# A MoE decoder trunk: token blocks of experts 0 and 1 multiplied out separately, and a narrower wait ahead of the extra block's gate and up loads

### What does this kernel compute?

```python
for layer in range(2):
    hn = _rmsnorm(x, norm_mix[layer], RMS_EPS)
    x = x + mixer(hn)                 # layer 0: RWKV-7 and pooling; layer 1: differential attention
    hn = _rmsnorm(x, norm_ffn[layer], RMS_EPS)
    x = x + _hier_moe(hn, ...)        # 512 tokens x 1024; top 1 of 4 groups, then top 2 of its 8 experts
return _rmsnorm(x, final_norm, RMS_EPS)

def expert_block(args):               # every expert: gate and up 1024 x 512, down 512 x 1024, f32
    xb, e = args
    return (jax.nn.silu(xb @ w_gate[e]) * (xb @ w_up[e])) @ w_down[e]
```

### What was edited?

The product that makes the blocks is split by expert into two of 64 columns each (in the same PSUM places). Block 0 is made where both were made; block 1 is made after expert 0's gate/up product and before the slots are spread over the partitions. That spreading now writes `bank_pair[2]` instead of `bank_pair[3]`. VectorE builds each half of `first_rows` by itself, and ScalarE copies block 1 after expert 0's tanh. In GpSimd's code for the extra blocks, the wait for expert 30's down product is moved behind the issue of the rows, gate and up loads.

```diff
--- before.py
+++ after.py
@@ -998,6 +998,17 @@
             for n in range(NC):
                 out_chunk(1, n)
 
+            def first_blocks(l, e):
+
+                cut = x_sb.rearrange("p i (q c) -> p i c q", c=NC)
+                pe.wait_ge(s_dpc, 2 * l + e + 1)
+                for c in range(NC):
+                    at_ = P * (c % 2) + TB * e
+                    for i in range(NT):
+                        ins = pe.matmul(first_bank(c)[:, at_:at_ + TB], cut[:, i, c, :], first_rows[:, i, TB * e:TB * e + TB], start=(i == 0), stop=(i == NT - 1))
+                    ins.then_inc(s_dp, 1)
+                pe.nop().then_inc(s_xt, 1)
+
             def norm_router(l):
                 n = 1 + 2 * l
                 cut = x_sb.rearrange("p i (q c) -> p i c q", c=NC)
@@ -1047,12 +1058,7 @@
                     ins = pe.matmul(bank(4)[:, 128:160], ones_, hot16[:, i, :], start=(i == 0), stop=(i == 3))
                 ins.then_inc(s_rk, 1)
 
-                pe.wait_ge(s_dpc, l + 1)
-                for c in range(NC):
-                    for i in range(NT):
-                        ins = pe.matmul(first_bank(c)[:, P * (c % 2):P * (c % 2) + P], cut[:, i, c, :], first_rows[:, i, :], start=(i == 0), stop=(i == NT - 1))
-                    ins.then_inc(s_dp, 1)
-                pe.nop().then_inc(s_xt, 2)
+                first_blocks(l, 0)
 
             def block_transposes(par):
                 cut = rows[par].rearrange("p (q c) -> p c q", c=NC)
@@ -1151,6 +1157,7 @@
                     if behind == 2:
                         combine(e - 2, par, (0, 1))
                     if behind == 0:
+                        first_blocks(l, 1)
                         slots_spread()
                     elif not last:
                         transposed(e + 1, 1 - par, n + 1 if par == 1 else n)
@@ -1163,9 +1170,8 @@
                 def slots_spread():
 
                     pe.wait_ge(s_dg, l + 1)
-                    pe.wait_ge(s_xr, B + 2)
                     for half in range(2):
-                        ins = pe.matmul(bank67[:, half, :], K("ones"), slot_diag[:, 512 * half:512 * half + 512], start=True, stop=True)
+                        ins = pe.matmul(bank_pair[2][:, half, :], K("ones"), slot_diag[:, 512 * half:512 * half + 512], start=True, stop=True)
                     ins.then_inc(s_sb, 1)
                     pe.wait_ge(s_slot, 4 * l + 4)
 
@@ -1632,8 +1638,9 @@
                 dve.wait_ge(s_rk, l + 1)
                 own.next(dve.scalar_tensor_tensor(out=key, in0=bank(4)[:, 0:128].rearrange("p (i e) -> p i e", i=NT)[:, :, 0:2], scalar=1.0, in1=hot16[:, :, 0:2], op0=ALU.add, op1=ALU.mult))
                 two = first_rows.rearrange("p i (k s) -> p i k s", k=2)
-                own.next(dve.tensor_tensor(two, K("one_to_64").unsqueeze(1).unsqueeze(1).to_broadcast([P, NT, 2, TB]), key.unsqueeze(3).to_broadcast([P, NT, 2, TB]), ALU.is_equal))
-                dve.tensor_tensor(first_rows, first_rows, over(cols["rstd"], P), ALU.mult).then_inc(s_dpc, 1)
+                for e in range(2):
+                    own.next(dve.tensor_tensor(two[:, :, e, :], K("one_to_64").unsqueeze(1).to_broadcast([P, NT, TB]), key[:, :, e:e + 1].to_broadcast([P, NT, TB]), ALU.is_equal))
+                    dve.tensor_tensor(two[:, :, e, :], two[:, :, e, :], over(cols["rstd"], TB), ALU.mult).then_inc(s_dpc, 1)
                 own.mark(dve.tensor_copy(rank, bank(4)[:, 0:128].rearrange("p (i e) -> p i e", i=NT)))
                 own.next(dve.tensor_copy(cnt, bank(4)[:, 128:160]))
                 own.next(dve.tensor_tensor(edges, cnt.unsqueeze(2).to_broadcast([P, EXPERTS, MORE]), K("block_edges").unsqueeze(1).to_broadcast([P, EXPERTS, MORE]), ALU.is_gt))
@@ -2149,23 +2156,23 @@
                         act.wait_ge(s_cm, 4 * (B + e - 1))
                     expert_rounded(par).then_inc(s_er, 1)
 
-                def first_copies():
-
-                    for par in range(2):
-                        for c in range(NC):
-                            act.wait_ge(s_dp, NC * l + c // 2 * 2 + 2)
-                            at_ = P * (c % 2) + TB * par
-                            ins = act.activation(xT[par][:, c, :], first_bank(c)[:, at_:at_ + TB], ACT.Copy, scale=cols[f"g_ffn{l}"][:, c:c + 1])
-                        ins.then_inc(s_xr, 1)
+                def first_copies(e):
+
+                    for c in range(NC):
+                        act.wait_ge(s_dp, NC * (2 * l + e) + c // 2 * 2 + 2)
+                        at_ = P * (c % 2) + TB * e
+                        ins = act.activation(xT[e][:, c, :], first_bank(c)[:, at_:at_ + TB], ACT.Copy, scale=cols[f"g_ffn{l}"][:, c:c + 1])
+                    ins.then_inc(s_xr, 1)
 
                 def first_step():
 
                     tanh(0, 0)
+                    first_copies(1)
                     act.wait_ge(s_disp, 16 * 2 * NT * (l + 1))
                     load_rows(2)
                     hround(0, 0)
                     act.wait_ge(s_sb, l + 1)
-                    act.activation(slot_row, bank67.rearrange("p a b -> p (a b)"), ACT.Copy).then_inc(s_sfb, 1)
+                    act.activation(slot_row, bank_pair[2].rearrange("p a b -> p (a b)"), ACT.Copy).then_inc(s_sfb, 1)
 
                 def step(e, par, last=False, rows_left=True):
 
@@ -2177,7 +2184,7 @@
                     eround(e - 1, 1 - par)
                     hround(e, par)
 
-                first_copies()
+                first_copies(0)
                 first_step()
                 step(1, 1)
                 step(2, 0)
@@ -2367,7 +2374,6 @@
                 pool.wait_ge(s_slot, 4 * l + 4)
                 pool.wait_ge(s_xt, EXPERTS * (l + 1) - 1)
                 pool.wait_ge(s_up, EXPERTS * (l + 1) - 1)
-                pool.wait_ge(s_down, EXPERTS * (l + 1) - 1)
                 v = s_ov[l]
                 n = pool.value_load(extra_tab[0:1, 0:1], min_val=0, max_val=EXTRA)
                 with pool.If(n > 0):
@@ -2376,6 +2382,7 @@
                         e = pool.value_load(extra_tab[0:1, bass.ds(b + 1, 1)], min_val=0, max_val=EXPERTS - 1)
                         pool.dma_start(slot_w(3), a["moe_w_gate"][l, bass.ds(e, 1)].rearrange("o (p c) n -> (o p) c n", c=NC)).then_inc(v["w"], 16)
                         pool.dma_start(slot_w(4), a["moe_w_up"][l, bass.ds(e, 1)].rearrange("o (p c) n -> (o p) c n", c=NC)).then_inc(v["w"], 16)
+                        pool.wait_ge(s_down, EXPERTS * (l + 1) - 1)
                         pool.dma_start(slot_w(5, 4), a["moe_w_down"][l, bass.ds(e, 1)].rearrange("o (p c) n -> (o p) c n", c=4)).then_inc(v["w_down"], 16)
                         wait_extra(pool, l, "combined", b, NT - 1)
```

### What does the profiler show before the change?

One profiled execution on the slowest core, in us unless ns is written; L12 is line 12 of the kernel. 1 busy time (PEld: TensorE's weight loads), 2 busy tenths in 40 slices (PEclk: granted clock), 3 DMA queues, 4 the chain that ended last, 5 costly groups with the idle time before them and its releaser, 6 DMA issues.

```text
span 1769.8 us, 28828 instructions
## 1 busy us (share of the span) xinstructions
PE 1591.8 (90%) x10878; PEld 898.9 (51%) x10878; DVE 885.0 (50%) x1240; ACT 486.3 (27%) x1316; POOL 168.2 (10%) x186
## 2 busy tenths in 40 slices
PE   6998878979999999999969998897999999999995
PEld 5666777665444333333347774576444434333332
DVE  3364443542555555555553536636255555555564
ACT  4643102232222221122133225533222222221111
POOL 3463221211000000000010000101000000000000
PEclk9998889989999999999979999898999999999997
DMA  8712000359999999999922231015999999999993
GB/s 262 277 51 65 4 4 3 112 202 371 421 421 421 421 422 421 421 422 421 418 73 95 76 115 47 1 48 219 389 421 421 421 421 422 421 421 422 421 381 147
DMA packets 93882, 484.21 MB, mean 274 GB/s; under 512 B 19661, under 2 KB 21197, under 8 KB 43022
## 3 DMA queue, kind: packets, MB, share of 16 engines
q1 hardware_dynamic: 81934, 452.12, 62.9%
q10 hardware_dynamic: 9056, 16.06, 2.4%
q0 software_dynamic: 2816, 14.94, 2.1%
HBM read 460.29 MB, written 22.81 MB: 273 GB/s over the span
## 4 chain that ended last, share of the span: by engine, by line
PE 51%; DMA 34%; DVE 7%; issue 2%; SPq 2%; ACT 2%; POOL 1%; DVEq 0%; POOLq 0%; ACTq 0%; PEldq 0%
DMA second_slot<-in_moe_w_up 33%; PE bank_pair L769 16%; PE bank_pair L1069 12%; PE bank_pair L1083 4%; PE bank_pair L751 4%; PE bank_pair L1091 3%; PE bank_pair L1053 2%; SPq L698 1%; DVE stat L1821 1%; PE bank_pair L1289 1%; PE bank_pair L1062 1%; PE bank_pair L1278 1%; DVE x_sb L1692 1%; PE bank_pair L1309 1%; DVE scratch L1453 1%
## 5 line engine op out<-in xcount | busy, mean ns | idle before, releaser
L1692 DVE SCALAR_TENSOR_TENSOR x_sb<-bank_pair,scratch,x_sb 128x1024 f32<-128x1024 f32 x260 | 321.5, 1278 | 5.3 <-PE bank_pair L1091 2.9
L1069 PE MATMUL bank_pair<-first_slot,scratch 128*64 128x512 f32 x512 | 231.3, 597 | 35.8 <-DMA second_slot<-in_moe_w_up 35.7
L1070 PE MATMUL bank_pair<-shared_scratch,scratch 128*64 128x512 f32 x528 | 239.6, 601 | 0.0
L1069 PE MATMUL bank_pair<-shared_scratch,scratch 128*64 128x512 f32 x496 | 225.4, 601 | 14.0 <-DMA shared_scratch<-in_moe_w_up 10.7
L1070 PE MATMUL bank_pair<-second_slot,scratch 128*64 128x512 f32 x512 | 231.3, 597 | 0.0
L1677 DVE SCALAR_TENSOR_TENSOR small_scratch<-small_scratch,bank_pair 64x512 f32<-64x512 f32 x65 | 44.2, 681 | 365.7 <-ACT small_scratch L2103 365.7
L1091 PE MATMUL bank_pair<-scratch_r 64*128 64x512 f32 x1040 | 188.2, 423 | 9.1 <-DVE x_sb L1692 7.7
L2103 ACT ACTIVATE small_scratch<-bank_pair 64x512 f32<-64x512 f32 x65 | 38.5, 592 | 543.9 <-PE bank_pair L1070 543.9
L1069 PEld LDWEIGHTS bank_pair<-first_slot,scratch 128*64 128x64 f32 x512 | 65.7, 136 | 181.5 <-issue 126.2
L1091 PEld LDWEIGHTS bank_pair<-scratch_r 64*128 64x128 f32 x1040 | 115.8, 191 | 78.6 <-issue 51.8
L1069 PEld LDWEIGHTS bank_pair<-shared_scratch,scratch 128*64 128x64 f32 x496 | 64.1, 137 | 155.4 <-issue 126.5
(11 more groups left out here) (329 smaller groups left out, 2358.6 us busy)
## 6 DMA issues: line engine op xcount, KB each, us to landing
shared_scratch<-in_moe_w_up SPq DMA_DIRECT2D x64, 1024.0 KB, 26.0
shared_scratch<-in_moe_w_down SPq DMA_DIRECT2D x64, 1024.0 KB, 26.0
third_slot<-in_moe_w_down SPq DMA_DIRECT2D x64, 1024.0 KB, 25.9
first_slot<-in_moe_w_gate SPq DMA_DIRECT2D x64, 1024.0 KB, 24.0
second_slot<-in_moe_w_up SPq DMA_DIRECT2D x64, 1024.0 KB, 26.2
shared_scratch<-in_moe_w_gate SPq DMA_DIRECT2D x60, 1024.0 KB, 24.0
scratch<-expert_rows ACTq DMA_DIRECT2D x30, 512.0 KB, 7.9
first_slot<-in_a_w_in SPq DMA_DIRECT2D x16, 512.0 KB, 9.1
```

Of the source, the lines that this page charges most:

```text
L1069: pe.matmul(o_[0:TB, :], xT[par][:, c, :], gate_w[:, c, :], start=(c == 0), stop=(c == NC - 1))
L1070: ins = pe.matmul(o_[TB:2 * TB, :], xT[par][:, c, :], up_w[:, c, :], start=(c == 0), stop=(c == NC - 1))
L1692: return dve.scalar_tensor_tensor(out=x_sb[:, i, :], in0=bank_pair[2 + i % 2].rearrange("p a b -> p (a b)"), scalar=expert_wts[:, i, bass. ...
```

### How fast was the old version?

| | |
|---|---|
| time, median of 3 (lowest to highest) | 1773.51 us (1772.88 to 1777.95) |
| profiled execution: time, span | 1771.41 us, 1769.8 us |
| PE busy | 1591.8 us, 90% |
| DVE / ACT / POOL busy | 50% / 27% / 10% |
| mean granted TensorE clock | 0.955 |
| data moved by DMA | 484.21 MB, mean 274 GB/s |
| chain that ended last, largest part | DMA second_slot<-in_moe_w_up, 33% |
| extra blocks run | none in layer 0, one in layer 1 |

### What happened to the run time?

New time over old: 1.0243, so slower.

The changed kernel takes 1815.9 us (median of 4, 1808.84 to 1821.84) against 1773.2 us for the kernel before (median of 4, 1765.8 to 1777.95): ratio 1.0243, 95% interval 1.019 to 1.0296, so it is about 43 us slower. The profiled execution has 1813.47 us and a span of 1811.8 us, 42.0 us longer than before.

The account below looks back on a forecast made before the run. The prediction took the expert stages as bound by the weight stream. It added 11 us a layer, 22 in all, and 5 us for the extra block's early loads: 1773.5 + 22 + 5 = 1800 us, between 1785 and 1811.

Parts of the forecast that it names:

- The end of a layer moves with every microsecond in which the stream stands still near its start: Expert stages: a stall of the weight stream near a layer's start delays its end; 11 us a layer, 22 in all.
- Each half loads all weights again and takes 11 to 15 us instead of 7.8: Block products: loading strided rows of x_sb sets the pace, so each half takes 11 to 15 us, not 7.8.
- Block 0 alone gives back 1 to 4 us, block 1 adds 11 to 14: Ahead of expert 1's product: block 0 saves 1 to 4 us, block 1 adds 11 to 14 at full clock.
- 0.24 us a record at clock 0.50 and 0.22 at 1.00: Block product before the change: pace a record, 4.29/18 and 5/23, said to hardly follow the clock.
- About 2 us of loads still queued soften this: Weight stream at 420.58: about 2 us of queued loads, an estimate, soften the 8 to 14 us delay of expert 1's product.
- Sharing costs expert 31 part of the 10 us, 5 us: End of the kernel: the extra block's early 4 MB take 10 us at 421 GB/s, costing expert 31's up weights 5 us.
- The extra block gains little: End of the kernel: earlier loads help the extra block little, since weights weren't what it waited for.
- The strongest way to the other side: Block products: 64 columns cost half, 7.8 us, extra loads fit in free time, ending at 1772; faster 0.04.

### Why the prediction had the direction right and the size wrong

**The main cause, as measured.** The kernel is 43 us slower (42.0 us in the profiled spans) because the weight stream of each layer starts later, 18.4 us in layer 0 and 19.0 in layer 1, counted from the start of the first block product to the issue of expert 3's first load (29.9 us before, 48.3 and 48.9 after). That load is the start of SyncE's steady stream of expert weights, which goes only once expert 1's gate/up product has passed its half. Behind it the stream takes 449 to 451 us in every kernel that was run, and 10 more in layer 1 where the extra block's loads go early. Most of the delay, 14.8 us a layer, is the second product, which stands in front of expert 1's gate product and reloads all weights: with both products widened to 128 columns, so that the clock was as before, the stretch from the first product to that load was 44.7 us. The other 3.5 to 4.2 us are the granted clock. A separate 12 us came at the end, from the extra block's early loads: 10.1 in the last up load of layer 1 and 2.1 behind it.

**"The end of a layer moves with every microsecond in which the stream stands still near its start" held.** With neighbouring channels as weights of the two products, in place of every eighth, expert 3's load went 10.6 and 11.8 us earlier in the two layers and the time fell by 20.6 us.

**"Each half loads all weights again and takes 11 to 15 us instead of 7.8" held in its mechanism, and its upper edge was just passed.** The halves took 15.51 and 15.41 us, and products of 128 columns in both places took the same, 15.56 and 15.43, so the columns don't set their time. With 64 columns but neighbouring channels as weights, they took 13.93 us at clock 0.50 and 7.29 at 1.00, so at full clock the stride doubles the time. It isn't the reason why half the columns cost the whole: without a stride and at full clock, 128 columns took at most 0.133 us a record (float32 products of layer 1's attention) and 64 columns 0.114. A record here is one matmul instruction of the trace with its own weight load, and a block product has 64. The Trainium skill says in "SBUF — State Buffer", under "Door 1: The DMA port swizzle", that accesses which cross to a new 16-byte line pay a penalty, so that float32 can be strided freely up to 4 elements; here the stride is 8, and the traces agree in direction, with 0.241 us against 0.114 a record at full clock.

**"Block 0 alone gives back 1 to 4 us, block 1 adds 11 to 14" is the term that failed first.** Block 0 gave back 0.06 us (15.57 to 15.51) and block 1 added 15.41. The argument for a pace set by weight loads was made and then not followed: if the loads set it, fewer columns save nothing. An allowance for a saving was left in the sum although the pace spoke against it. The pace was also read too finely: "0.24 us a record at clock 0.50 and 0.22 at 1.00" divides by the count of records in a window of 5 us, and such a window counts 23 of them at clock 0.50 too, in the changed kernel (392 to 397 us). The whole product took 15.57/64 = 0.243 us a record, at clock 0.50 at its start and at 1.00 at its end. The two products alone, without the 2 us of softening and the clock, put expert 1's gate product 15.35 us later, where 8 to 14 was said; in all it came 18.4 us later in layer 0. The sum then took 11 us, the middle of 8 to 14, and never subtracted the 2 us of softening that it names; with them it would have been 9 a layer.

**The clock was missing from the sum.** The prediction took the 128-column pace "at full clock" over to the narrow products. In them the clock stayed at 0.50, or fell back to it. Their own time didn't suffer, but what followed did: expert 0's gate and up product, with the copy ahead of it, took 9.6 us instead of 7.8 in layer 0 and 10.2 in layer 1 (from the end of the first block product), and the spreading of slots 3.47 instead of 1.92 us. With 128 columns in both products the clock was 1.00, the same two stretches took 7.8 and 1.72 us, and expert 3's loads went 3.5 to 4.2 us earlier. The Trainium skill has this in "TensorE: Matmul & The Clock Gate", under "Part 1: The HAM clock gate": "the default state is throttled, and activity releases the throttle." The runs agree in part. After TensorE's wait of 10.5 us at the end of layer 1 the grant was 0.50, and it was back at 1.00 about 4 us into the gate product. But busy time as the records have it doesn't decide it: TensorE and its weight loads are busy for the whole of both kinds of product, and yet the grant was 0.50 in most of the one and rose to 1.00, or stayed there, in the other. What does decide it stays open here.

**"About 2 us of loads still queued soften this" fits, but its size isn't shown.** The stretch behind the issue became 2.0 us shorter in layer 0 and 0.5 in layer 1. In the kernel before with only the extra loads moved, layer 0 has the same code and was 1.3 us shorter too, so differences of this size come from one execution to the next. In all, 11 us a layer was forecast and 16.4 and 18.6 came.

**"Sharing costs expert 31 part of the 10 us, 5 us" was too small by half.** The early loads cost the whole 10: the last up load of layer 1 took 35.64 us instead of 25.55, and put into the kernel before by themselves they made it 35.97 and the kernel's time 1.01 times as long (1.0066 to 1.0135). With these loads held back again in the changed kernel it took 25.51. The extra block's gate and up weights, 4.2 MB from the first issue at 1729.23 to the last landing near 1750.0, came at 202 GB/s, about half of the 421. At that rate some nine tenths of them (an estimate) came through before expert 31's up weights were complete, at 1747.71. The Trainium skill says in "DMA: Bandwidth & Descriptors", under "Queues, rings and completion order", that each DMA engine goes round robin between the queues that have work; an equal share for the GpSimd queue agrees with that. The gate product behind the long wait of 10.5 us then started at clock 0.50 (0.85 us a step against 0.42), which is 2.1 us more. "The extra block gains little" held, in that it gained nothing: after the changed kernel's last additions its gate product waited for the same ScalarE copies as before.

**"The strongest way to the other side", half the columns at half the cost,** didn't come in: the halves cost the whole.

### What carries over to other kernels?

Before a product is split by its moving columns, ask what paces it: here its time a record was the same at both clocks, so the weight loads paced it, and each part cost as much as the whole. A time that does follow the clock doesn't mean that fewer columns save time: compare it with a product of another width (here at most 0.133 us a record with 128 columns and 0.114 with 64). Where a saturated weight stream sets the end, a product put ahead of the one that releases the stream's next load is paid nearly in full (here 18.4 us at the release, 16.4 at the end of layer 0), and a load brought forward into the stream can take its whole transfer time from what the chain waits for (here 10.1 us for 4.2 MB). A stretch of TensorE work that leaves the granted clock low is charged to the instructions behind it, so add those when sizing it.

### What did the hardware show that wasn't expected?

- A float32 weight load of 128x128 with a stride of 8 elements paced its product at 0.241 to 0.243 us a record, with 64 columns mostly at clock 0.50 (15.51 and 15.41 us for 64 records) and with 128 columns mostly at 1.00 (15.56 and 15.43). Without the stride and with 64 columns it was 0.218 us at 0.50 and 0.114 at 1.00.
- With PE and weight loads shown busy without a gap, the granted clock fell from 1.00 to 0.50 within the second 64-column strided product; it stayed at 1.00 in the 128-column strided one and in the second 64-column one without the stride, which lasted only 7.29 us. A first product of 64 columns stayed at 0.50 from start to end, 15.51 us with the stride and 13.93 without; a first one of 128 columns was at 1.00 from 6 us after its start at the latest.
- A load of 4 MB on the GpSimd queue got about half of a DMA bandwidth that the SyncE queue had been filling alone, and delayed the SyncE queue's waiting transfer by 10.1 us, near the 10.0 us that its bytes need by themselves at 421 GB/s.
